# A gated group norm: the variance as one product with a block matrix, roots over whole units of tokens, and a scan with reversed sums

**Profile.** One profiled execution on the slowest core, in us unless ns is written; L12 is line 12 of the kernel. 1 busy time (PEld: TensorE's weight loads), 2 busy tenths in 40 slices (PEclk: granted clock), 3 DMA queues, 4 the chain that ended last, 5 costly groups with the idle time before them and its releaser, 6 DMA issues. The chain is left out here.

```text
span 4647.0 us, 110987 instructions
## 1 busy us (share of the span) xinstructions
PE 4233.1 (91%) x49144; PEld 3572.5 (77%) x49144; DVE 1974.5 (42%) x3547; ACT 1383.1 (30%) x2896; POOL 1288.7 (28%) x882
## 2 busy tenths in 40 slices
PE   5999798999999997897967888888878999999999
PEld 5888666888888886775757877777755888888888
DVE  4111163253252341226217887877833154143341
ACT  2111174211111111236314555555532211011111
POOL 3111132311111113310106665665512311111111
PEclk8999899999999998898978999999988999999999
DMA  3122243311313213121232222222232311312213
GB/s 122 60 62 70 85 120 78 100 40 60 105 39 97 69 40 109 56 77 40 87 94 68 78 78 78 78 70 69 64 130 76 121 37 43 125 37 83 86 36 104
DMA packets 398973, 356.55 MB, mean 77 GB/s; under 512 B 62848, under 2 KB 370176, under 8 KB 396320
## 3 DMA queue, kind: packets, MB, share of 16 engines
q1 hardware_dynamic: 398496, 349.44, 24.3%
HBM read 247.13 MB, written 102.24 MB: 75 GB/s over the span
## 5 line engine op out<-in xcount | busy, mean ns | idle before, releaser
L417 POOL TENSOR_TENSOR f_wlow<-f_raw,f_whigh 128x1024 fp32r<-128x1024 f32 (+1 forms) x152 | 360.2, 2370 | 1675.8 <-ACT f_whigh L507 1675.8
L487 PE MATMUL f_ps<-fx_hh,f_whigh 128*128 128x512 f32 (+1 forms) x2112 | 529.8, 359 | 0.0
L487 PE MATMUL f_ps<-fx_hl,f_whigh 128*128 128x512 f32 (+1 forms) x2112 | 528.9, 358 | 0.0
L487 PE MATMUL f_ps<-fx_hh,f_wlow 128*128 128x512 f32 (+1 forms) x2112 | 528.6, 358 | 0.0
L507 ACT ACTIVATE f_whigh<-f_raw 128x1024 fp32r<-128x1024 f32 (+1 forms) x152 | 156.5, 1030 | 889.9 <-PE f_ps L487 863.2
L487 PEld LDWEIGHTS f_ps<-fx_hl,f_whigh 128*128 128x128 f32 x2112 | 349.0, 189 | 65.5
L487 PEld LDWEIGHTS f_ps<-fx_hh,f_wlow 128*128 128x128 f32 x2112 | 349.1, 189 | 65.2
L487 PEld LDWEIGHTS f_ps<-fx_hh,f_whigh 128*128 128x128 f32 x2112 | 349.3, 189 | 64.7
L487 PE MATMUL f_ps<-mo_oh,f_whigh 128*128 128x512 f32 (+1 forms) x1440 | 362.9, 360 | 25.6 <-POOL f_wlow L417 25.6
L487 PE MATMUL f_ps<-mo_ol,f_whigh 128*128 128x512 f32 (+1 forms) x1440 | 360.3, 359 | 0.0
L487 PE MATMUL f_ps<-mo_oh,f_wlow 128*128 128x512 f32 (+1 forms) x1440 | 359.7, 358 | 0.0
(11 more groups left out here) (268 smaller groups left out, 8464.5 us busy)
## 6 DMA issues: line engine op xcount, KB each, us to landing
f_xo<-xres SPq DMA_DIRECT2D x64, 640.0 KB
xres<-f_xo SPq DMA_DIRECT2D x48, 640.0 KB, 2.9
f_raw<-in_ffn_w_gate SPq DMA_DIRECT2D x44, 512.0 KB
f_raw<-in_ffn_w_up SPq DMA_DIRECT2D x44, 512.0 KB
sc_rk<-rkvl SPq DMA_DIRECT2D x80, 256.0 KB
rkvl<-ri_ot SPq DMA_DIRECT2D x28, 640.0 KB
f_raw<-in_ffn_w_down SPq DMA_DIRECT2D x32, 448.0 KB
qkv_raw<-in_na_w_qkv SPq DMA_DIRECT2D x24, 512.0 KB, 5.6
```

Of the source, the lines that this page charges most:

```text
L417: nc.gpsimd.tensor_tensor(wlow[:, m % 2, 0:kt], raw[:, 0:kt], whigh[:, m % 2, 0:kt].bitcast(F32), ALU.subtract).then_inc(cut_lo, 1)
L487: last = nc.tensor.matmul(ps[:, m % 2, n, 0:count], w[:, m % 2, k], x[:, k, t0:t0 + count], start=(k == 0 and w is whigh and x is xh), sto ...
```

**Timings so far.**

| | before |
|---|---|
| time, median of 3 runs | 4653.74 us (4652.84 to 4654.21) |
| time of the profiled execution | 4648.82 us |
| its span in the trace | 4647.0 us |
| busy: PE, DVE, ACT, POOL | 91%, 42%, 30%, 28% |
| mean granted TensorE clock | 0.956 |
| scan stage, about | 2430 to 3427 us of the span |
| gate stage, first product to last result | 3440.8 to 3570.7 us of the span |

**Reference program.**

```python
seq = tuple(jnp.moveaxis(_flip_bwd(z), 2, 0) for z in (r2, w_h, k_h, v2, aa, bb))   # direction 1 runs backwards
_, ys = lax.scan(_wkv7_step, S0, seq)
y = jnp.sum(_flip_bwd(jnp.moveaxis(ys, 0, 2)), axis=0)
mean = jnp.mean(y, axis=-1, keepdims=True)                  # over the 64 channels of a head
var = jnp.mean(jnp.square(y - mean), axis=-1, keepdims=True)
yn = ((y - mean) * lax.rsqrt(var + GN_EPS)).reshape(b, t, d) * ln_w + ln_b
bonus = jnp.sum(jnp.sum(r_h[None] * k_h * r_k, axis=-1, keepdims=True), axis=0) * v_h
out = ((yn + bonus.reshape(b, t, d)) * g) @ w_o             # g = sigmoid(xg @ g1) @ g2
```

**Change tried.** In the gate stage the variance is one product of the block matrix (ones within a head) with the squares, so that each of the 64 channels of a head holds the sum. ScalarE takes the root of the whole unit out of PSUM, with the division by 64 as the scale and the small constant as the bias. VectorE inverts the whole unit and multiplies it with the centred values from SBUF. The products that spread the roots, the tile `sums` and the tile `r` are gone; `sq` has four buffers. VectorE's list is set in a new order: invert one unit ahead, norm, multiply one unit behind, add. ScalarE squares a unit before it takes the root of the unit before. In the scan the backward sums are one scan over reversed views in place of a forward scan, a copy and a subtraction, and both scans stand in slot 4, not in slot 3 (with the rest in slot 4).

```diff
-                    nc.vector.tensor_tensor_scan(run[:], restart[:], sg[:, 1], 0.0, ALU.mult, ALU.add).then_inc(d_run, 1)
-
-                def sums_back(G):
-                    dve.wait_ge(d_run, G + 1)
-                    back, ahead = (t.rearrange("p (u n) -> p u n", n=C) for t in (cum[:, 1], run[:]))
-                    nc.vector.tensor_copy(back[:, :, 0:1], ahead[:, :, C - 1:C])
-                    nc.vector.tensor_tensor(back[:, :, 1:C], ahead[:, :, C - 1:C].to_broadcast([P, U, C - 1]),
-                                            ahead[:, :, 0:C - 1], ALU.subtract).then_inc(d_cum, 1)
+                    back, ahead = (strided(t[:], 2 * W - 1, [[-1, W]]) for t in (cum, sg))
+                    nc.vector.tensor_tensor_scan(back, restart[:], ahead, 0.0, ALU.mult, ALU.add).then_inc(d_cum, 1)
...
-                        if n == 3 and group(I + 3):
+                        if n == 4 and group(I + 3):
                             sums(I + 3)
-                        if n == 4 and group(I + 3):
-                            sums_back(I + 3)
...
                 def sum_squares(u):
...
                     pe.wait_ge(squared, u + 1)
                     if u >= 2:
-                        pe.wait_ge(averaged, u - 1)
-                    for b in range(n // P):
-                        last = nc.tensor.matmul(sums[:, u % 2, 2 * b:2 * b + 2], sq[:, u % 2, b * P:(b + 1) * P], block64[:, 0:P:HD],
-                                                start=True, stop=True)
-                    last.then_inc(summed, 1)
+                        pe.wait_ge(rooted, u - 1)
+                    nc.tensor.matmul(wide[:, u % 2, 0:n], block64[:], sq[:, u % 4, 0:n], start=True, stop=True).then_inc(summed, 1)
...
-                def spread_roots(u):
...
-                    for b in range(n // P):
-                        for h, rows in enumerate(halves):
-                            last = nc.tensor.matmul(wide[rows, u % 2, b * P:(b + 1) * P], r[:, u % 2, b, h:h + 1].to_broadcast([P, HD]),
-                                                    ident[:], start=True, stop=True)
-                    last.then_inc(spread, 1)
...
-                for u in range(NU + 2):
+                for u in range(NU + 1):
                     if u < NU:
                         centre_unit(u)
-                    if 1 <= u <= NU:
+                    if u:
                         sum_squares(u - 1)
                         gate_unit(u - 1)
-                    if u >= 2:
-                        spread_roots(u - 2)
...
                 def root(u):
-                    nb = TOK_GROUPS[units[u][1]][1] // P
-                    act.wait_ge(averaged, u + 1)
-                    nc.scalar.activation(r[:, u % 2, 0:nb], r[:, u % 2, 0:nb], ACT.Sqrt).then_inc(rooted, 1)
+                    n = TOK_GROUPS[units[u][1]][1]
+                    act.wait_ge(summed, u + 1)
+                    nc.scalar.activation(sq[:, u % 4, 0:n], wide[:, u % 2, 0:n], ACT.Sqrt, bias=eps[:, 0:1], scale=1.0 / HD).then_inc(rooted, 1)
...
                 for u in range(NU + 3):
+                    if u < NU:
+                        squares(u)
                     if 1 <= u <= NU:
                         root(u - 1)
-                    if u < NU:
-                        squares(u)
                     if u >= 3:
                         high(u - 3)
...
+                def invert(u):
+                    n = TOK_GROUPS[units[u][1]][1]
                     dve.wait_ge(rooted, u + 1)
-                    nc.vector.reciprocal(r[:, u % 2, 0:nb], r[:, u % 2, 0:nb]).then_inc(inverted, 1)
...
+                    nc.vector.reciprocal(sq[:, u % 4, 0:n], sq[:, u % 4, 0:n]).then_inc(inverted, 1)
...
-                for u in range(NU + 2):
-                    if 1 <= u <= NU:
-                        roots(u - 1)
-                    if u >= 2:
-                        leave(u - 2)
...
+                invert(0)
+                for u in range(NU):
+                    if u + 1 < NU:
+                        invert(u + 1)
+                    norm(u)
+                    if u:
+                        multiply(u - 1)
+                    add(u)
+                multiply(NU - 1)
```

More of the change, by code:

```diff
@@ L1435, in rwkv_scan @@
         cum = ph.sb("cum", [P, Z, W])
-        run = ph.sb("run", [P, W])
         exb = ph.sb("exb", [P, Z, U, C + 1])
@@ L1480, in rwkv_scan @@
         a_pt, a_turn = ph.sems("a_pt", Z), ph.sems("a_turn", Z)
-        d_start, d_cum, d_run, d_tb, d_rec, d_bonus, d_two, d_st, a_y = (
-            ph.sem(x) for x in ("d_start", "d_cum", "d_run", "d_tb", "d_rec", "d_bonus", "d_two", "d_st", "a_y"))
+        d_start, d_cum, d_tb, d_rec, d_bonus, d_two, d_st, a_y = (
+            ph.sem(x) for x in ("d_start", "d_cum", "d_tb", "d_rec", "d_bonus", "d_two", "d_st", "a_y"))
         d_bm, d_gram, d_first, d_t, d_r = (ph.sems(x, Z) for x in ("d_bm", "d_gram", "d_first", "d_t", "d_r"))
@@ L2148, in rwkv_gate @@
     NU = len(units)
-    halves = (slice(0, HD), slice(HD, P))
     with Phase(nc, "rg") as ph:
-        ident = ph.sb("ident", [P, P])
         centre = ph.sb("centre", [P, P])
@@ L2159, in rwkv_gate @@
         bt = ph.sb("bt", [P, 3, T])
-        sq = ph.sb("sq", [P, 2, 512])
+        sq = ph.sb("sq", [P, 4, 512])
         yc = ph.sb("yc", [P, 4, 512])
         t = ph.sb("t", [P, 4, 512])
-        r = ph.sb("r", [P, 2, 4, 2])
+        eps = ph.sb("eps", [P, 1])
         cen = ph.ps("cen", [P, 2, 512])
@@ L2166, in rwkv_gate @@
         gate = ph.ps("gate", [P, 2, 512])
-        sums = ph.ps("sums", [P, 2, 512])
         small_in, gate_in, y_in, b_in = ph.sem("small_in"), ph.sem("gate_in"), ph.sems("y_in", 3), ph.sems("b_in", 3)
-        centred, squared, weighted, summed, averaged, rooted, inverted, spread, gated = (
-            ph.sem(x) for x in ("centred", "squared", "weighted", "summed", "averaged", "rooted", "inverted", "spread", "gated"))
+        centred, squared, weighted, summed, eps_set, rooted, inverted, gated = (
+            ph.sem(x) for x in ("centred", "squared", "weighted", "summed", "eps_set", "rooted", "inverted", "gated"))
         normed, added, multiplied, out_hi, out_lo = (ph.sem(x) for x in ("normed", "added", "multiplied", "out_hi", "out_lo"))
@@ L2184, in _ @@
                 sp.dma_start(block64[:], consts["block64"]).then_inc(small_in, 16)
-                sp.dma_start(ident[:], consts["ident"]).then_inc(small_in, 16)
                 load(0)
@@ L2208, in sum_squares @@
                 def sum_squares(u):
-                    p, g = units[u]
-                    t0, n = TOK_GROUPS[g]
+                    n = TOK_GROUPS[units[u][1]][1]
                     pe.wait_ge(squared, u + 1)
                     if u >= 2:
-                        pe.wait_ge(averaged, u - 1)
-                    for b in range(n // P):
-                        last = nc.tensor.matmul(sums[:, u % 2, 2 * b:2 * b + 2], sq[:, u % 2, b * P:(b + 1) * P], block64[:, 0:P:HD],
-                                                start=True, stop=True)
-                    last.then_inc(summed, 1)
+                        pe.wait_ge(rooted, u - 1)
+                    nc.tensor.matmul(wide[:, u % 2, 0:n], block64[:], sq[:, u % 4, 0:n], start=True, stop=True).then_inc(summed, 1)
                 def gate_unit(u):
@@ L2228, in gate_unit @@
                                      start=False, stop=True).then_inc(gated, 1)
-                def spread_roots(u):
-                    p, g = units[u]
-                    t0, n = TOK_GROUPS[g]
-                    pe.wait_ge(inverted, u + 1)
-                    if u >= 2:
-                        pe.wait_ge(normed, u - 1)
-                    for b in range(n // P):
-                        for h, rows in enumerate(halves):
-                            last = nc.tensor.matmul(wide[rows, u % 2, b * P:(b + 1) * P], r[:, u % 2, b, h:h + 1].to_broadcast([P, HD]),
-                                                    ident[:], start=True, stop=True)
-                    last.then_inc(spread, 1)
-                pe.wait_ge(small_in, 80)
-                for u in range(NU + 2):
+                pe.wait_ge(small_in, 64)
+                for u in range(NU + 1):
                     if u < NU:
                         centre_unit(u)
-                    if 1 <= u <= NU:
+                    if u:
                         sum_squares(u - 1)
                         gate_unit(u - 1)
-                    if u >= 2:
-                        spread_roots(u - 2)
             @block.scalar
@@ L2257, in squares @@
                     act.wait_ge(centred, u + 1)
-                    if u >= 2:
-                        act.wait_ge(summed, u - 1)
-                    nc.scalar.activation(sq[:, u % 2, 0:n], cen[:, u % 2, 0:n], ACT.Square).then_inc(squared, 1)
                     if u >= 4:
                         act.wait_ge(normed, u - 3)
+                    nc.scalar.activation(sq[:, u % 4, 0:n], cen[:, u % 2, 0:n], ACT.Square).then_inc(squared, 1)
```

(41 more changed lines are left out.)

**Estimate beforehand.** The prediction took a serial loop through TensorE, ScalarE and VectorE to bound the gate stage. Loop 90, clock 44, less scan 10 made about +122 us: 4775 us, range 4728 to 4830, chance of slower 0.92.

**Effect.** Run time went up by 3.2%.

| | before | after |
|---|---|---|
| time, median of 4 | 4653.29 us | 4802.27 us |
| ratio, 95% interval | | 1.0321 (1.0303 to 1.0339) |
| span of the profiled execution | 4647.0 us | 4798.3 us |
| first to last norm of the gate stage (start of the multiplication that gives rg_t) | 3454.1 to 3567.9, 113.8 us | 3456.0 to 3718.7, 262.7 us |
| scan stage, first product to last copy of a result | 2429.4 to 3425.8 us | 2426.5 to 3424.9 us |

The change made the kernel 3.2% slower, by 149.0 us. The stretch between the first and the last norm grew by 148.9 us (262.7 - 113.8); in these two executions the scan and the last part are as long as before, within 2 us.

A forecast was written before the change was run, and what follows sets the result against it.

The forecast's parts named there:

- The loop: Gate stage: one unit walks gate to multiply serially, about 26 us a pair against 14.2; 22 steps add about 90 us.
- The clock: Gate stage: TensorE idles some 5 us a step; bursts starting near 1.2 GHz add about 2 us a step, 44 us.
- The scan: Scan stage: VectorE operations of 0.41 and 0.17 us go for each of 40 groups, saving 10 us of at most 24.
- The alternative of a faster kernel: Gate wait does not bind, VectorE streams 13.5 us a pair, scan gives 24 us: 4625 us; chance of faster 0.06.

**Why the prediction was right, and where its terms were off.**

**The main cause.** The change made the kernel 149.0 us slower because its new order in the gate stage closes a loop through three engines: a gate product waits until an older unit is multiplied (two PSUM buffers); behind it on TensorE stand the centre product and the sum of squares of the next unit, whose root VectorE needs for a reciprocal that it does ahead of the multiplication which frees the next gate product. One step holds all of these one after another, and in the waits TensorE's clock falls. With the multiplication moved ahead of the reciprocal, and nothing else changed, the stage took 115.9 us from the first to the last norm in place of 262.7 (113.8 before the change), and the kernel's ratio to before was 1.0009 (0.9999 to 1.0019) in place of 1.0321. With four buffers for the gate product in place of two it took 126.3 us and 1.0029.

**The loop.** The prediction said that gate, centre, sum of squares, root, reciprocal, norm and multiplication follow one another in each step: about 26 us for a pair of heads at the full clock against 14.2 before, 90 us over the stage. With TensorE kept busy in its waits by products that nobody reads, the clock was 1.00 and a pair took 27.1 us; the loop alone cost 78.6 us (192.4 us from the first to the last norm, less 113.8). The mechanism is shown and the size is close, in part by luck. Before the change a pair took 15.0 us (norms three units apart) and not 14.2: the 113.8 us from the first to the last of 24 norms hold 23 steps and not 24. So both rates were about 1 us too low, and their difference, 12 us a pair, came out right. What is 11 us too much lies in the count: 20 steps went at the loop's pace and not 22 (from the second norm to the 22nd 181.5 us in place of 100.1), and the steps at the two ends of the stage were 2.8 us shorter than before.

**The clock.** The prediction saw that the granted clock before was 0.54 in a stretch at the stage's end where TensorE was busy half the time, and added 2 us a step for bursts (the products between two waits) that start at the low level: 44 us. The mechanism held and the term was too small: it is 70.3 us (262.7 us less the 192.4 us with the waits filled). The clock of the stage was 0.64, and after waits of 3.7 to 5 us nearly whole bursts ran at the low level, 1.2 GHz: the two products of a gate of 512 columns took 4.00 us and not 2.08, those of a centre 3.58 and not 1.82, which adds 3.7 us to a step that has both. The Trainium skill (TensorE: Matmul & The Clock Gate, "What's actually happening") says that the gate lets through either all or half of the 2.4 GHz pulses and that recent activity decides which. The trace agrees: the granted clock was 0.50 in the stage's first products (3437 to 3444 us), behind a wait of 15.2 us, and 1.00 with the waits filled, and the same gate product of 256 columns took 1.22 us after a wait of 3.70 us, and 0.70 us in the run whose waits were filled.

**The scan.** Here a step failed. The prediction took 10 us off for a copy of 0.17 us and a subtraction of 0.41 us that go for each of 40 groups. The scan's part alone measured a ratio of 1.0001 (0.9992 to 1.0010), so nothing of it came through. VectorE was busy about 80% of the scan, but it was not what the scan waited for: its busy time fell by 48 us, twice the 24 us that the prediction allowed at most, as the first of the two scans also got faster in its new slot (1415 to 713 ns in the mean); and its wait for TensorE's inversion products rose from 64.9 to 129.2 us with the change.

**The sum.** 90 + 44 - 10 made +122 us with the prediction's rounding; 79 + 70 + 0 were measured. The clock came out 26 us above its term and the scan 10 us, the loop 11 us below. That the last two nearly cancel is luck; the clock's term is why the time came out 27 us above the forecast, in the upper part of the range. The alternative of a faster kernel, that the gate wait does not bind, fell: TensorE waited for it in 22 of 24 steps.

**The long reciprocal.** It is a real cost: 3.35 us for 512 columns, 67.5 us in the stage. It is not the cause of the loss by itself, as all of it was there in the run with the multiplication moved ahead, which took 115.9 us. It probably takes the gain, though: in 90 us of that run's stage TensorE was busy 74.1 us, where it had been busy 88.9 before the change, but VectorE was busy 77.9 and not 40.0. No run with a shorter inversion tests this. The Trainium skill (VectorE: DVE Perf Modes, "First, the fixed hardware budget") says that the reciprocal is an iterated divide with a repeat count of 8. No run here shows the repeats, but the trace shows the price: (3349 - 1752) / 256 = 6.2 ns a column, against (628 - 368) / 256 = 1.0 ns for the multiplication behind it, about six times as much.

**What to carry to other kernels.**

Where each engine works through a fixed list, follow one buffer's release round all the lists before trusting sums of busy time: here no engine was short of capacity (in 240 us of the changed stage TensorE was busy 151 us and VectorE 84), and the place of one instruction was worth 146.8 us (262.7 us from the first to the last norm, less 115.9). When a loop leaves TensorE waiting for some microseconds in each step, price its products at the low clock, as the rows show it, and not only at the full one. Work taken off an engine that is busy 80% of a stage can be worth nothing, as in the scan here, if that engine is the one that waits.

**What was not expected of the hardware.**

More work made the kernel faster: extra products of about 3 to 4.5 us in each wait, with 0.75 to 1.10 us of idle time left, held the clock at 1.00 and saved 70.3 us of the stage. The first of the two scans in the scan stage took 1415 ns in the mean before and 713 ns after, in the same form and on the same data, only in another slot. The traces show what it met there. The view of its line before and after, and the timeline of one group before the change (the first row is GpSimd's, two records):

```profile
L1911 DVE TENSOR_TENSOR_SCAN sc_cum<-sc_restart,sc_sg x40: 691/1024/2318, 2435.3 to 3353.0; 128x256 f32<-128x256 f32 x40
```

```profile
L1910 DVE TENSOR_TENSOR_SCAN sc_cum<-sc_restart,sc_sg x40: 691/692/1551, 2432.4 to 3355.5; 128x256 f32<-128x256 f32 x40
```

```profile
2920.68 3.07 POOL L2118 TENSOR_TENSOR sc_bl<-sc_bm,sc_m_level 128x512 f32<-128x512 f32 x2
...
2923.41 0.89 DVE L1911 TENSOR_TENSOR_SCAN sc_cum<-sc_restart,sc_sg 128x256 f32<-128x256 f32 x1 [0.17 <-ACT sc_sg L1797]
```

Before, 34 of the 40 took longer than 0.70 us. Each of them ran into GpSimd's multiplication that gives sc_bl and ended 0.54 to 0.55 us after it, as here: GpSimd ends at 2923.75 (2920.68 + 3.07) and the scan at 2924.30 (2923.41 + 0.89). In the new slot 39 of 40 took 0.69 us, and the one that did not (1.55 us) ended 0.55 us after such a multiplication too. So the scan seems to wait for that operation; no run moved GpSimd's work alone to test it.
